# Expert weights in 11264-byte rows, two pieces to a transfer, in a two-layer decoder step

### What is the reference?

```python
def swiglu(x, w_gate, w_up, w_down):
    return (jax.nn.silu(x @ w_gate) * (x @ w_up)) @ w_down

def moe_swiglu(x, w_router, w_gate, w_up, w_down):
    logits = (x @ w_router).astype(jnp.float32)
    top_val, top_idx = lax.top_k(logits, TOP_K_EXPERTS)
    gate = jax.nn.softmax(top_val, axis=-1)
    combine = ...                       # (token, expert) weights
    out = jnp.zeros_like(x)
    for e in range(N_EXPERTS):
        out = out + combine[..., e:e + 1] * swiglu(x, w_gate[e], w_up[e], w_down[e])
    return out
```

### What does the change do?

The host lays the experts' weights out in one array, indexed by expert, phase and pair of pieces; in it each partition has the two pieces of a pair one after the other, 2 x 1408 x 4 = 11264 bytes. SyncE loads a pair by one transfer of 1408 KB, into the place where the two pieces lay before. A pair has one semaphore in all three buffers. A pair's load waits until the second of its two pieces' places is free. The wait for the fourth output matmul group moves from piece 13 to piece 12.

```diff
+def expert_pairs(inputs):
+
+    gate, up, down = (np.asarray(inputs[f"moe_{n}"])[0] for n in ("gate", "up", "down"))
+    wide = lambda w: w.reshape(NE, KC // 2, 2, P, 2, FH).transpose(4, 0, 1, 3, 2, 5)
+    low = down.reshape(NE, 2, P, KC // 2, 2 * FH).transpose(1, 0, 3, 2, 4)
+    packed = np.zeros((NE, 6, KC // 2, P, 2 * FH), np.float32)
+    for half in range(2):
+        packed[:, 2 * half] = wide(gate)[half].reshape(NE, KC // 2, P, 2 * FH)
+        packed[:, 2 * half + 1] = wide(up)[half].reshape(NE, KC // 2, P, 2 * FH)
+        packed[:, 4 + half] = low[half]
     return packed
...
-        return (slot_in[i], _sum[i], 16) if part == 2 else (*pieces_in[KC // 2 * part + i // 2], 32)
+        return (slot_in[i // 2], _sum[i // 2], 16) if part == 2 else (*pieces_in[KC // 2 * part + i // 2], 16)
...
-        def piece_load(n):
-
-            e, ph, i = n // (6 * KC) % NE, n // KC % 6, n % KC
-            name, half = PHASES[ph], int(PHASES[ph][-1])
-            if name.startswith("down"):
-                src = I["moe_down"][0, e][half * FH:(half + 1) * FH, :].rearrange("(p m) d -> p (m d)", p=P)
-                src = src[:, FH * i:FH * (i + 1)]
-            else:
-                w = I["moe_gate" if name.startswith("gate") else "moe_up"][0, e]
-                src = w[P * i:P * (i + 1), half * FH:(half + 1) * FH]
-            sp.dma_start(parts[PART_OF[ph]][:, FH * i:FH * (i + 1)], src).then_inc(piece_in(PART_OF[ph], i)[0], 16)
+        def pair_load(n):
+
+            e, ph, j = n // (6 * KC) % NE, n // KC % 6, n % KC // 2
+            sp.dma_start(parts[PART_OF[ph]][:, 2 * FH * j:2 * FH * (j + 1)],
+                         I["experts"][e, ph, j]).then_inc(piece_in(PART_OF[ph], 2 * j)[0], 16)
...
-            for n in range(6 * KC * NE):
+            for n in range(0, 6 * KC * NE, 2):
                 if n == KC:
                     sp.wait_ge(om_mm, KC + 2)
                     sp.wait_ge(out_done, 16 * (OUT_1 + 1))
-                if n == KC + 5:
+                if n == KC + 4:
                     sp.wait_ge(om_mm, KC + 4)
...
-                    done, first, per, value = piece_free(n - 3 * KC)
+                    done, first, per, value = piece_free(n + 1 - 3 * KC)
                     sp.wait_ge(done, blk * per + (first + value))
-                piece_load(n)
+                pair_load(n)
```

More of the change, by code:

```diff
@@ L182, in slots_of_weights @@
         packed[i, 0:t.shape[0], 0:t.shape[1]] = t
+    return packed
+def expert_pairs(inputs):
[7 more added lines that the diff above has]
+        packed[:, 4 + half] = low[half]
     return packed
@@ L2980, in build @@
     ctx.close()
-INPUTS = ["cache_k", "cache_v", "cache_idx_k", "moe_router", "moe_gate", "moe_up",
-          "moe_down", "norm_final"]
+INPUTS = ["cache_k", "cache_v", "cache_idx_k", "moe_router", "norm_final"]
 OUTPUTS = [("y_prompt", (1, TP, D)), ("y_sample", (NB, TS, D)), ("k_prompt", (1, 1, TP, NKV, HD)),
@@ L3001, in laid_out @@
     arrays["weights"] = slots_of_weights(inputs)
+    arrays["experts"] = expert_pairs(inputs)
     arrays["pages"] = np.repeat(np.asarray(inputs["page_table"]).T, ROWS, axis=0)
```

### What does the profiler show before the change?

The page is one execution under the profiler, slowest core; times in us unless marked ns, Lnnn a source line. Parts: engine busy times, 40 slices in busy tenths (PEclk is TensorE's granted clock), DMA queues, the critical chain, the costliest instruction groups (busy, mean ns, idle before and its releaser), DMA issues.

```text
span 1453.5 us, 38010 instructions
## 1 busy us (share of the span) xinstructions
PE 1393.2 (96%) x17236; PEld 963.1 (66%) x17236; DVE 491.3 (34%) x1053; ACT 214.1 (15%) x480; POOL 188.3 (13%) x227
## 2 busy tenths in 40 slices
PE   7899999999999999977989999999999999999997
PEld 5677877777777777777645656656565665656553
DVE  3698321111026548765341212013121201312153
ACT  3143110000004312234110000000000000000002
POOL 5157000000000325025130000000000000000100
PEclk9999999999999999999999999999999999999999
DMA  9453044334433420105859999999999999999992
GB/s 378 168 200 102 2 174 157 134 116 161 157 102 116 131 74 3 61 3 185 346 202 388 403 414 413 402 414 403 415 403 414 413 404 412 396 413 405 411 388 107
DMA packets 86011, 377.53 MB, mean 260 GB/s; under 512 B 11968, under 2 KB 12960, under 8 KB 85595
## 3 DMA queue, kind: packets, MB, share of 16 engines
q1 hardware_dynamic: 77712, 353.77, 62.4%
q0 software_dynamic: 4832, 17.17, 3.2%
q10 hardware_dynamic: 3306, 4.17, 0.8%
HBM read 367.15 MB, written 7.91 MB: 258 GB/s over the span
## 4 chain that ended last, share of the span: by engine, by line
PE 90%; DVE 6%; DMA 2%; issue 1%; ACT 1%; SPq 0%; DVEq 0%
PE bk L1596 30%; PE bk L1613 16%; PE bk L1079 12%; PE bk L787 10%; PE bk L1092 6%; PE bk L1511 2%; PE bk L992 2%; DMA part<-in_moe_down 2%; PE bk L1186 1%; DVE left L2165 1%; DVE tops L2163 1%; PE bk L1107 1%; PE bk L828 1%; PE bk L1128 1%; PE bk L1553 0%
## 5 line engine op out<-in xcount | busy, mean ns | idle before, releaser
L1596 PE MATMUL bk<-part,xe 128*32 128x352 f32 x6144 | 459.1, 459 | 2.4 <-DVE xe L2635 2.4
L1596 PEld LDWEIGHTS bk<-part,xe 128*32 128x32 f32 x6144 | 261.1, 110 | 195.3 <-issue 137.2
L1613 PE MATMUL bk<-part,hidT 128*32 128x256 f32 x4224 | 232.6, 379 | 0.5 <-DMA part<-in_moe_down 0.5
L1613 PEld LDWEIGHTS bk<-part,hidT 128*32 128x32 f32 x4224 | 151.1, 109 | 79.3 <-issue 1.5
L1079 PE MATMUL bk<-xn,ring 128*128 128x288 f32 x704 | 171.2, 406 | 1.1 <-DVE xn L2243 1.1
L1079 PEld LDWEIGHTS bk<-xn,ring 128*128 128x128 f32 x704 | 133.7, 190 | 38.2 <-DVE xn L2243 1.3
L2703 DVE TENSOR_TENSOR hp<-sg,bk 128x352 f32<-128x352 f32 x48 | 37.3, 777 | 353.7 <-PE bk L1596 353.6
L787 PE MATMUL bk<-mx,ring 128*128 128x288 f32 x384 | 98.3, 415 | 0.0
L787 PE MATMUL bk<-xg,ring 128*128 128x288 f32 x336 | 86.4, 415 | 10.0 <-DMA ring<-in_weights 8.3
L787 PEld LDWEIGHTS bk<-mx,ring 128*128 128x128 f32 x384 | 73.3, 194 | 21.1 <-issue 0.8
L1092 PE MATMUL bk<-hid,ring 128*128 128x288 f32 x352 | 85.5, 406 | 0.0
(11 more groups left out here) (546 smaller groups left out, 1251.3 us busy)
## 6 DMA issues: line engine op xcount, KB each, us to landing
part<-in_moe_gate SPq DMA_DIRECT2D x128, 704.0 KB
part<-in_moe_up SPq DMA_DIRECT2D x128, 704.0 KB, 14.6
part<-in_moe_down SPq DMA_DIRECT2D x128, 704.0 KB, 15.3
ring<-in_weights SPq DMA_DIRECT2D x121, 512.0 KB, 4.4
ro<-in_weights SPq DMA_DIRECT2D x8, 512.0 KB, 9.6
expert_rows<-ye ACTq DMA_DIRECT2D x7, 384.0 KB, 7.0
Ss<-in_states SPq DMA_DIRECT2D x1, 2048.0 KB, 7.5
out_wkv_sample<-Ss SPq DMA_DIRECT2D x8, 256.0 KB, 2.3
```

Source lines behind the costliest of these rows:

```text
L1596: last = mm(banks[g][32 * c:32 * c + 32, 0:FQ], xe[:, k, 32 * g:32 * g + 32], parts[PART_OF[ph]][:, FH * k + FQ * c:FH * k + FQ * c + FQ], ...
L1613: last = mm(down_bk[g // 2][32 * q:32 * q + 32, 256 * (g % 2):256 * (g % 2) + 256], hidT[:, half, g, 32 * m:32 * m + 32], parts[PART_OF[ph ...
```

### How long did it take before?

| what | value |
|---|---|
| median of 3 runs | 1457.83 us (1456.18 to 1457.89) |
| span of the profiled execution | 1453.5 us |
| TensorE matmul busy | 1393.2 us (96%) |
| VectorE busy | 491.3 us (34%) |
| ScalarE busy | 214.1 us (15%) |
| read from HBM | 367.15 MB |
| weight transfers of the experts | 3 x 128, 704 KB each |

### What happened to the run time?

Change in run time: +0.35%.

The changed kernel took 1462.36 us (median of 8 runs, 1460.27 to 1467.14), beside 1457.18 us (8 runs, 1454.9 to 1460.0) for the kernel before: a ratio of 1.0035, with a 95% interval of 1.0022 to 1.0048. It is about 5 us slower. The profiled execution has a span of 1459.3 us, 5.8 us above that of before.

A forecast was written before the change was run, and what follows sets the result against it. The prediction took TensorE as the bound, with weight transfers almost as tight. From 1457.83 us it subtracted 0.5 to 1.0 us for one wait in the last expert, forecasting 1457.0 us, between 1454.8 and 1459.6.

The forecast's parts named there:

- TensorE sets the pace: Throughout the experts, two matmul runs of 56.50 and 28.27 us fill 84.77 of each 85.29 us; the change removes none.
- the same for every expert: Across the experts, each was said to start 85.29 us after the one before, without exception.
- The wait of 0.5 us for a load of down weights in the last expert: Last expert's matmuls: the only wait for a weight transfer, 0.5 us, perhaps as much again in the weight loads beside it.
- longer rows may move a little faster: Weight transfers: slightly faster rows bring the last expert's load in time, saving 0.5 to 1.0 us, about 1457 us.
- waiting for both pieces of a pair: Last expert's weight load: at an unchanged rate, the wait can add up to one piece's time, 1.8 us, giving 1459.
- The strongest way to slower: Last seven experts: 11264-byte rows move 2.5% too slowly for TensorE, adding 15 us, 1473 us; slower by over 0.2%: 0.12.
- What the change can remove is therefore that wait in the last expert: Last expert: the only possible gain is its weight-load wait, 0.5 us and perhaps as much again beside it.

### Why was the prediction wrong?

The main cause of the measured loss: 11264-byte weight rows slow down the small transfers that run beside them, and in the last expert VectorE waits for four gathers of output rows before it makes the hidden activations that TensorE's next phase waits for. The activations came 41.2 us behind the copy of the previous expert's output and not 35.3, TensorE waited 2.6 us for them, and behind the wait 192 matmuls ran partly at half clock and took 15.86 us in place of some 14.1 (four such phases took 56.50 us in the kernel before). The wait and the slower phase are 4.3 us together. In the profiled executions the last expert took 3.5 us longer than before, where it had a wait of its own, 0.5 us for a weight load; the timed medians are 5.2 us apart. Three edits of the changed kernel show it. With the four sums of gathered rows put behind the hidden activations, and the weight rows left long, the ratio to the kernel before fell from 1.0035 to 0.9995 (0.9977 to 1.0012). With 5632-byte rows in the last expert alone it was 1.0000 (0.9981 to 1.0019); with 11264-byte rows in the last expert alone and 5632-byte rows in the other seven, 1.0032 (1.0017 to 1.0048).

Point by point:

- That TensorE sets the pace, at 85.29 us for an expert, was read rightly. From the second expert on the starts are still 85.29 us apart in the kernel after (841.77, 927.06, 1012.35 us), and no busy time was saved. Only "the same for every expert" is too wide: before the change the first expert took 86.8 us (752.66 to 839.45).
- The wait of 0.5 us for a load of down weights in the last expert, the one thing to be gained, is gone after the change. But it was also gone in the kernel before with only the sums moved, so it isn't a fixed cost, and that the change removed it isn't shown.
- That longer rows may move a little faster was right: 422 GB/s in 840 to 890 us against 414. It was worth nothing, as TensorE sets the pace.
- That waiting for both pieces of a pair may cost up to 1.8 us didn't come about: no matmul waited for a weight transfer after the change, nor with four pieces to a transfer.
- The strongest way to slower was the wrong one. It let the weights move 2.5% slower and fall behind TensorE (1473 us); they moved faster, 411 GB/s in 1240 to 1320 us against 405.
- The step that failed is "What the change can remove is therefore that wait in the last expert". It took the weight loads for the only transfers that the change can reach, and closed the sum at 0.5 to 1.0 us gained. The other transfers of the stage were never priced: the store of an expert's output went from 7.0 to 8.5 us and the gathers of an expert's tokens from 9.1 to 10.8. The waits of the kernel before had shown the place: in the last expert VectorE waited 27.5 us for gathers of output rows, four times and up to 16.7 us, ahead of the activations that TensorE waits for, and these were ready with only 3.3 us to spare. The chain of one store and four gathers got 5.9 us longer, which used that up.

One part stays open. In the profiled executions 2.3 us of the 5.8 us lie ahead of the last expert, most of it in a first gate phase of 30.12 us against 28.61, at a granted clock of 0.79. One of the two other kernels with long rows throughout had it too (30.15 us, the sums moved), the other not (28.61 us, four pieces to a row), nor had the kernel with long rows in all but the last expert (28.61 us). The rest, 0.8 us, is within the scatter of the start: the first expert's matmuls began between 750.24 and 755.34 us in the profiled executions of the eight kernels. With the loss in the last expert taken away, the interval of the changed kernel's ratio ends at 1.0012, or 1.7 us, so a small cost of this kind is neither shown nor excluded.

How a longer weight row delays a small transfer is argued from the sizes, not seen on a single engine. The queue of the weights dropped from 77712 packets to 50064, which is 192 x 144: 128 rows and 16 short writes for each transfer saved (the packets under 512 bytes dropped by 192 x 16, from 11968 to 8896), so the trace counts a weight row as one packet. At 414 GB/s over 16 engines a 5632-byte row takes 0.22 us, at 422 GB/s an 11264-byte row 0.43 us and a 22528-byte row 0.85 us. If each row of the 96-row store (six on an engine, if they are spread evenly) waits for one weight row, that gives by estimate 1.3 us more with 11264 bytes and 3.8 more with 22528; the store measured 7.0, 8.5 and 10.9 us, 1.5 and 3.9 more. The Trainium skill, in "DMA: Bandwidth & Descriptors", section "Queues, rings and completion order", says that a DMA engine takes turns between its queues and changes over only after a whole packet; the landing times here agree with it if a turn is one row. The same section calls 9 to 17 descriptors a typical packet; the 144 packets that the trace counts for a transfer are nine on each of 16 engines, all that a transfer has there. The runs speak against so long a turn: with pairs loaded in 5632-byte rows a transfer was as large as in the changed kernel, 1408 KB, and yet the store landed in 7.0 us and not 8.5.

### What carries over to other kernels?

A longer row in a bulk load was paid for here by the small transfers that ran beside it, although the bulk load itself gained rate. Before widening rows, list the small transfers in the same stretch, find which engine waits for them and how much time that wait has to spare: here 3.3 us against 5.9 us of added latency over a chain of one store and four gathers. It can be enough to order the waiting engine's work so that what the busiest engine waits for comes ahead of what waits for a transfer; here that alone took away the loss that the timed runs can show.

### What did the runs show of the hardware?

- Landing times of small transfers rose with the row length of the load beside them, from 5632 to 11264 to 22528 bytes: store of 96 rows 7.0, 8.5, 10.9 us; gathers of tokens 9.1, 10.8, 13.8 us. The weights' own rate in 1000 to 1080 us rose little: 414, 418, 423 GB/s.
- A wait of 2.6 us after a long full stretch at full clock was followed in one execution by a granted clock of 0.55 in 1399 to 1402 us, and the next 192 matmuls took 15.86 us; after a wait of 1.9 us in another the clock stayed at 1.00 in that window, and they took 14.41 us, 0.3 more than a quarter of the 56.50 us for four such phases.
